# Late norms: feed-forward products on weighted x, gate and up scaled afterwards; y turned by diagonal products and scaled at its copy

**Profiler page.** How to read it: one execution, slowest core, us unless ns; L and a number is a source line. 1 busy time by engine, 2 the same in 40 slices (tenths; PEclk the granted TensorE clock), 3 DMA queues, 4 the chain that set the end, 5 groups by cost and what they waited for, 6 DMA issues and landing times.

```text
span 1609.0 us, 20619 instructions
## 1 busy us (share of the span) xinstructions
PE 1521.0 (95%) x7551; PEld 1283.9 (80%) x7551; DVE 807.3 (50%) x1606; ACT 404.8 (25%) x858; POOL 221.9 (14%) x224
## 2 busy tenths in 40 slices
PE   6998998899899999999999999999899999999996
PEld 5786686788787777777778888888768888888885
DVE  3411796607668768768764300122555545553322
ACT  3121413513434534533533210000211011010002
POOL 1000121002422422422420520000000000000000
PEclk8999898999999999999999999999989999999998
DMA  7102024023442443441535524221303222202301
GB/s 218 53 14 79 13 57 138 14 80 116 125 136 93 140 142 97 141 138 65 154 118 187 170 67 130 79 79 55 103 29 103 79 79 91 92 20 73 126 19 54
DMA packets 159842, 151.43 MB, mean 94 GB/s; under 512 B 12138, under 2 KB 150922, under 8 KB 158234
## 3 DMA queue, kind: packets, MB, share of 16 engines
q1 hardware_dynamic: 152642, 134.28, 27.1%
q0 software_dynamic: 2816, 8.39, 1.8%
q10 hardware_dynamic: 4320, 7.87, 1.7%
HBM read 137.38 MB, written 13.37 MB: 94 GB/s over the span
## 4 chain that ended last, share of the span: by engine, by line
PE 74%; DVE 14%; ACT 4%; issue 3%; DMA 3%; POOL 2%; DVEq 0%; SPq 0%; ACTq 0%; POOLq 0%
PE ps L475 33%; PE ps L1207 24%; PE ps L1223 4%; DVE work L1952 2%; PE ps L795 1%; DVE work L1862 1%; PE ps L945 1%; PE ps L1056 1%; PE ps L1050 1%; DVE ring L1989 1%; DVE work L1984 1%; DVE ring L1979 1%; ACT work L1472 1%; DVE ssm_o L1810 1%; PE ps L828 1%
## 5 line engine op out<-in xcount | busy, mean ns | idle before, releaser
L475 PE MATMUL ps<-xn,ring 128*128 128x260 f32 (+1 forms) x2752 | 634.7, 389 | 5.8 <-ACT work L1344 1.9
L475 PEld LDWEIGHTS ps<-xn,ring 128*128 128x128 f32 (+1 forms) x2752 | 523.2, 192 | 91.7 <-issue 5.0
L475 PE MATMUL ps<-ssm_o,ring 128*128 128x260 f32 x512 | 114.6, 383 | 2.0 <-DMA ring<-in_w_ssm_br 2.0
L475 PEld LDWEIGHTS ps<-ssm_o,ring 128*128 128x128 f32 x512 | 96.4, 190 | 16.7 <-issue 2.3
L1207 PE MATMUL ps<-uT,ring 128*128 128x260 f32 x352 | 84.9, 384 | 0.0
L1947 DVE SCALAR_TENSOR_TENSOR work<-work 128x512 f32<-128x512 f32 x96 | 67.6, 768 | 25.3 <-ACT work L1472 25.3
L1207 PEld LDWEIGHTS ps<-uT,ring 128*128 128x128 f32 x352 | 67.4, 192 | 10.5
L2305 POOL TENSOR_TENSOR ring<-ring 128x512 f32<-128x512 f32 x32 | 41.5, 1305 | 248.6 <-ACT ring L1459 174.1
L1607 ACT ACTIVATE work<-ps 128x260 f32<-128x260 f32 x30 | 11.6, 387 | 194.2 <-PE ps L1207 194.2
L2166 DVE TENSOR_TENSOR work<-ps,work 128x260 f32<-128x260 f32 x30 | 12.9, 429 | 91.0 <-PE ps L1207 91.0
L475 PE MATMUL ps<-uT,ring 128*128 128x260 f32 x256 | 56.9, 383 | 0.4 <-DVE uT L2103 0.4
(11 more groups left out here) (432 smaller groups left out, 2332.0 us busy)
## 6 DMA issues: line engine op xcount, KB each, us to landing
ring<-in_w_in SPq DMA_DIRECT2D x34, 1024.0 KB, 5.3
ring<-in_w_ffn_gate SPq DMA_DIRECT2D x11, 1024.0 KB, 5.2
ring<-in_w_ffn_up SPq DMA_DIRECT2D x11, 1024.0 KB, 5.3
ring<-in_w_in SPq DMA_DIRECT2D x16, 512.0 KB, 8.0
work<-in_state_ssm SPq DMA_DIRECT2D x16, 512.0 KB, 8.0
work<-sample_rows SPq DMA_DIRECT2D x8, 1024.0 KB, 4.7
out<-work SPq DMA_DIRECT2D x16, 512.0 KB, 4.3
ring<-in_w_ssm_br SPq DMA_DIRECT2D x8, 1024.0 KB, 9.4
```

Of the source, the lines that this page charges most:

```text
L475: mm = pe.matmul(ps[0:m, 2 * pair + h, 0:TH], lhs[k], rhs[k][:, h * TH:(h + 1) * TH], start=(k == 0), stop=(k == len(lhs) - 1))
```

**Timings so far.**

| | before |
|---|---|
| time, median of 3 (lowest to highest) | 1608.11 us (1606.71 to 1610.08) |
| profiled execution, its own time / its span | 1610.84 us / 1609.0 us |
| TensorE busy | 1521.0 us, 95% of the span |
| VectorE busy | 807.3 us, 50% |
| ScalarE busy | 404.8 us, 25% |
| GpSimd busy | 221.9 us, 14% |
| TensorE's granted clock, mean | 0.969 |
| chain of waits that ended last | TensorE 74%, VectorE 14%, ScalarE 4%, issue 3%, DMA 3%, GpSimd 2% |

**Task.**

```python
def rmsnorm(x, w):
    xf = x.astype(F32)
    y = xf * lax.rsqrt(jnp.mean(xf * xf, axis=-1, keepdims=True) + EPS)
...
def merge_and_ffn(x, attn_o, ssm_o, ga, gm, w_attn_br, w_ssm_br, w_out, norm2_w, w_ffn_gate, w_ffn_up, w_ffn_down):
    mix = jax.nn.sigmoid(ga) * (attn_o @ w_attn_br) + jax.nn.sigmoid(gm) * (ssm_o @ w_ssm_br)
    x = x + mix @ w_out
    h = rmsnorm(x, norm2_w)
    return x + (jax.nn.silu(h @ w_ffn_gate) * (h @ w_ffn_up)) @ w_ffn_down
...
    y_prompt = rmsnorm(xp, normf_w)
    y_sample = rmsnorm(xs, normf_w)
```

**Patch.** The weight of the second norm is multiplied into `xn` without the norm, during the output projection (`weighted`), and block 4's products read that. The norm is formed after the head of block 4, and every gate block is multiplied by it before the tanh, and the product of gate and sigmoid once more after it, which stands for the factor of up (`scaled`). For y, `xT` itself is the stationary operand against eight diagonal matrices of the last weight, which GpSimd fills (`norm_diag`); the reciprocal root is the scale of the copies out of PSUM, the first half of the channels on ScalarE, the second on VectorE. Two semaphores for page loads are also merged into one (not shown).

```diff
...
         sq2s[0] = sq2s[1] = [sq2[:, 0, :], sq2[:, 1, :]]
         sqsums = [sqsum, sqsum, gate[:, 0, :]]
-        rbcs = [rbc, rbc, gate[:, 1, :]]
+        rbcs = [rbc, ssm_flat[:, 7800:7800 + T]]
+        norm_diag = [ring[:, (2, 5)[k // 4]].rearrange("p k c -> p (k c)")[:, 1536 + (k % 4) * P:1536 + (k % 4 + 1) * P]
+                     for k in range(KT)]
+        Y_BANKS = [(0, 1), (2, 7), (3, 4), (5, 6), (0, 1)]
         raw_flat = raw.rearrange("p i t -> p (i t)")
...
-
-        def rms_pe(pe, i, e):
-            pe.wait_ge(S("squares_added"), 7 * i + 5)
-            sum_squares(pe, e, sqsums[i])
-            spread_norm(pe, e)
         def square(act, i, k, ready=None):
...
             for b in range(4):
-                sp.wait_ge(S("y_ready"), 2 * b + 2)
+                sp.wait_ge(S("y_ready"), b + 1)
+                sp.wait_ge(S("y_ready_2"), b + 1)
                 sp.dma_start(y_prompt[0, b * P:(b + 1) * P, :], ytok[:, b, :]).then_inc(S("stored"), 16)
-            sp.wait_ge(S("y_ready"), 10)
+            sp.wait_ge(S("y_ready"), 5)
+            sp.wait_ge(S("y_ready_2"), 5)
             sp.dma_start(y_sample[:, 0, :], ystok[0:NB, :]).then_inc(S("stored"), 16)
             sp.wait_ge(S("stored"), 12 * 16)
...
                     product_1(q + 1)
                 tail(q, sums=first)
-            rms_pe(pe, 1, NORM2)
             product_1(Q_FFN, ready=("norm_ready", KT))
...
                 product_6(q, sums=first)
                 head(q, sums=first)
+                if first is not None:
+                    pe.wait_ge(S("squares_added"), 7 + 5)
+                    sum_squares(pe, NORM2, sqsums[1])
                 if q + 1 < Q_DOWN:
                     product_1(q + 1)
                 else:
                     product_1(q + 1, m1=10, ready=("hid_ready", 0))
+                if first is not None:
+                    spread_norm(pe, NORM2)
                 tail(q, sums=first)
...
                     product_1(q + 1)
                 tail(q, sums=first)
-            rms_pe(pe, 2, NORMF)
-
+
+            def y_turn(b, k0, k1):
+
+                n = P if b < 4 else NB
+                for k in range(k0, k1):
+                    mm = pe.matmul(ps[0:n, Y_BANKS[b][k // 4], (k % 4) * P:(k % 4 + 1) * P],
+                                   xT[:, k, b * P:b * P + n], norm_diag[k], start=True, stop=True)
+                if k1 == KT:
+                    mm.then_inc(S("y_turned"), 1)
+
+            pe.wait_ge(S("diag_ready"), KT)
+            pe.wait_ge(S("combined"), 5 * (Q_END - 1))
+            pe.wait_ge(S("c11_out"), Q_END - 1)
+            pe.wait_ge(S("res_added"), KT + 6)
+            y_turn(0, 0, 6)
+            y_turn(1, 0, 6)
+            pe.wait_ge(S("res_added"), 2 * KT)
+            y_turn(0, 6, KT)
+            y_turn(1, 6, KT)
+            pe.wait_ge(S("squares_added"), 7 * 2 + 5)
+            sum_squares(pe, NORMF, sqsums[2])
             pe.wait_ge(S("combined"), 5 * Q_END)
             pe.wait_ge(S("c11_out"), Q_END)
-            for b in range(5):
-                n = P if b < 4 else NB
-                if b >= 2:
-                    pe.wait_ge(S("y_ready"), 2 * b - 2)
-                for k in range(KT):
-                    if b == 0:
-                        pe.wait_ge(S("norm_ready"), 2 * KT + k + 1)
-                    mm = pe.transpose(ps[0:n, 2 * (b % 2) + k // 4, (k % 4) * P:(k % 4 + 1) * P],
-                                      xn[:, k, b * P:b * P + n], ident)
-                mm.then_inc(S("y_turned"), 1)
+            y_turn(2, 0, KT)
+            y_turn(3, 0, 4)
+            pe.wait_ge(S("norm_recip"), 2 * NORMF + 2)
+            y_turn(3, 4, KT)
+            pe.wait_ge(S("y_ready"), 1)
+            pe.wait_ge(S("y_ready_2"), 1)
+            y_turn(4, 0, KT)
...
             residual(Q_OUT, 0, 1)
-            root_norm(act, NORM2, D)
-            copy_norm(act, NORM2, rbcs[1])
             for i in range(11):
...
                 if i:
                     act.wait_ge(S("hid_ready"), i)
+                else:
+                    root_norm(act, NORM2, D)
                 copy_1(q + 1, stages)
-                act.wait_ge(S("c11_out"), q + 1)
+                if i == 0:
+                    copy_norm(act, NORM2, rbcs[1])
                 for j in range(2):
-                    act.wait_ge(S("combined"), 5 * q + MADE_C12 + j)
+                    act.wait_ge(S("scaled"), 4 * i + j + 1)
                     if i:
                         act.wait_ge(S("silu_h"), 2 * i - 1 + j)
...
             residual(Q_DOWN, KT, 2)
             root_norm(act, NORMF, D)
-            copy_norm(act, NORMF, rbcs[2])
+            act.wait_ge(S("norm_recip"), 2 * NORMF + 2)
             for b in range(5):
                 n = P if b < 4 else NB
                 dst = ytok[:, b, :] if b < 4 else ystok[0:NB, :]
                 act.wait_ge(S("y_turned"), b + 1)
-                for h in range(2):
-                    act.activation(dst[:, h * 512:(h + 1) * 512], ps[0:n, 2 * (b % 2) + h, :], ACT.Copy).then_inc(S("y_ready"), 1)
+                act.activation(dst[:, 0:512], ps[0:n, Y_BANKS[b][0], :], ACT.Identity,
+                               scale=rt[0:n, b:b + 1]).then_inc(S("y_ready"), 1)
...
                     if q + 1 < Q_END:
                         weight_sums(q + 1)
+                    if u and i == 1:
+                        weighted(u - 1)
                     if u:
                         if u > 1:
...
                         v.wait_ge(S("combined"), 5 * q + MADE_C12 + j)
                         v.tensor_tensor(xT[:, 2 * u + j, :], xT[:, 2 * u + j, :], stages[j], ALU.add).then_inc(S("res_added"), 1)
+                if i == 1:
+                    weighted(3)
                 add_square(v, i, 6)
                 add_square(v, i, 7)
-            residual(Q_OUT, 1)
-            rms_dve(v, 1, NORM2, 8)
-            for m in range(4):
+            def weighted(m):
+
+                for k in (2 * m, 2 * m + 1):
+                    v.wait_ge(S("res_added"), k + 1)
+                    v.tensor_scalar(xn[:, k, :], xT[:, k, :], vec[:, 8 + k:9 + k], None, ALU.mult).then_inc(S("norm_ready"), 1)
                 v.wait_ge(S("norm_ready"), KT + 2 * m + 2)
                 sums(XN_B, XN_T, m, SUMS_XN)
+            residual(Q_OUT, 1)
+
             def hidden(i):
                 q = Q_FFN + 2 * i + 1
                 v.wait_ge(S("c11_out"), q + 1)
-                v.wait_ge(S("silu_h"), 2 * i + 2)
+                v.wait_ge(S("scaled"), 4 * i + 4)
                 for j in range(2):
                     v.wait_ge(S("combined"), 5 * q + MADE_C12 + j)
...
                 if i:
                     hidden(i - 1)
+                if i == 0:
+                    recip_norm(v, NORM2)
                 add_others(q, h)
+                if i == 0:
+                    v.wait_ge(S("norm_copied"), 2 * NORM2 + 2)
+                v.wait_ge(S("c11_out"), q + 1)
+                for j in range(2):
+                    v.wait_ge(S("combined"), 5 * q + MADE_C12 + j)
+                    v.tensor_tensor(h[j], h[j], rbcs[1], ALU.mult).then_inc(S("scaled"), 1)
                 add_u2(q + 1, stages)
                 weight_sums(q + 2)
...
                     v.wait_ge(S("gate_read"), 2 * i + j + 1)
                     v.scalar_tensor_tensor(h[j], gate[:, j, :], 1.0, h[j], ALU.add, ALU.mult).then_inc(S("silu_h"), 1)
+                for j in range(2):
+                    v.wait_ge(S("silu_h"), 2 * i + j + 1)
+                    v.tensor_tensor(h[j], h[j], rbcs[1], ALU.mult).then_inc(S("scaled"), 1)
                 add_others(q + 1, stages)
             hidden(10)
             residual(Q_DOWN, 2)
-            rms_dve(v, 2, NORMF, 16)
+            recip_norm(v, NORMF)
+            v.wait_ge(S("norm_recip"), 2 * NORMF + 2)
+            for b in range(5):
+                n = P if b < 4 else NB
+                dst = ytok[:, b, :] if b < 4 else ystok[0:NB, :]
+                v.wait_ge(S("y_turned"), b + 1)
+                v.tensor_scalar(dst[:, 512:1024], ps[0:n, Y_BANKS[b][1], :], rt[0:n, b:b + 1], None,
+                                ALU.mult).then_inc(S("y_ready_2"), 1)
...
                                              bass.IndirectOffsetOnAxis(gidx[:, c:c + 1], 0)
                                              ).then_inc(S("values_in" if kind else "keys_in"), 16)
+
+            g.wait_ge(S("product_done"), 6 * (Q_DOWN - 1))
+            for k in range(KT):
+                g.tensor_scalar(norm_diag[k], ident, vec[:, 16 + k:17 + k], None, ALU.mult).then_inc(S("diag_ready"), 1)
...
```

More of the change, by code:

```diff
@@ L713, in load_sbr @@
                 load(sp, SBR_SLOTS[it][1], w_block(w_ssm_br, it * 256, k0=D), freed[1])
-            sp.dma_start(pgb32[:], page_table.rearrange("b n -> (b n)").partition_broadcast(P)).then_inc(S("pgb_in"), 16)
+            sp.dma_start(pgb32[:], page_table.rearrange("b n -> (b n)").partition_broadcast(P)).then_inc(S("pages_in"), 16)
             group_io(NG - 1, False, last=True)
```

(2 more changed lines are left out.)

**Effect.** Run time went down by 1.2%.

| | before | after |
|---|---|---|
| time, median (lowest to highest) | 1607.51 us (1606.71 to 1610.08), 4 runs | 1588.54 us (1587.85 to 1588.86), 4 runs |
| ratio after / before | | 0.9879, 95% interval 0.9862 to 0.9896 |
| profiled execution, its own time / its span | 1610.84 / 1609.0 us | 1588.77 / 1587.0 us |
| TensorE busy / VectorE busy | 1521.0 / 807.3 us | 1512.3 / 829.6 us |
| TensorE's granted clock, mean | 0.969 | 0.978 |

The kernel is 19.0 us faster by the medians. The two spans differ by 22.0 us, and 2.9 us of that lie ahead of the late norms, in code that is the same in both but for the merged semaphore: the first product of output block 0 began at 1110.16 us before and at 1107.24 after.

The account below looks back on a forecast made before the run. TensorE was taken to bound the kernel, stopping only at the two late norms. A net gain of 10.4 us at the second norm and 5 at the end, 15.4 together, gave 1593 us, range 1587 to 1602.

Parts of the forecast that it names:

- Where the time is lost (the two late norms): Where the change acts, TensorE bounds the kernel and stops only twice, at the two late norms.
- The gap at the second norm: Last output product to block 4's head end, plus the norm's sums and spreading: 13.7 us in place of 27.0, gain 13.3.
- The price on VectorE: Output blocks: weightings and differences delay the tail's additions, some 2 us in the last block, 0.5 to 1.5 in two before.
- The feed-forward multiplications cost nothing: Feed-forward pairs: four more VectorE multiplications, 2.6 us each pair, covered by a 1.01 us wait and the next block's first product.
- The strongest way to the other side: Rival: multiplications hold up the tail in all 11 pairs, 28.6 us against 15.4 gained, about 1621 us; chance of slower 0.03.
- The end: After the last tail: scaling and later transposes go, turning costs two instructions a tile; last copy near 1600.5 us, 5 sooner.

Follow-up runs that it names:

- the feed-forward half alone: Only the second norm's part of the change put into the kernel before, last norm and turning of y as before: 1598.91 us, ratio 0.9938.
- the y half alone: Only the last norm's part put into the kernel before (products with the diagonal, scale at the copy), second norm as before: 1597.59 us, ratio 0.9927.

**Why the prediction was right in its direction and range, and where its sizes were off.**

The prediction gave 1593 us, 15.4 us faster, from 10.4 us at the second norm and 5 at the end. The kernel gained 19.0. By stretches of the traces the second norm gave 8.5 us and the end 10.6. With the feed-forward half alone the kernel took 1598.91 us and with the y half alone 1597.59, against 1609.13 before. The main cause is that TensorE no longer stands idle while a norm is formed: at the second norm the stretch from the last output product to the end of block 4's head fell from 27.02 to 9.85 us, and at the end the stretch from the last tail to the end of the span fell from 24.47 to 13.86. Three rows of the chain of waits before, which the sizes below rest on (lines 511 and 512 spread the norm, 1301 transposes y):

```profile
1165.63 2.07 PE ps L511 x8
1167.70 0.54 PE ps L512 x2
...
1598.67 3.87 PE ps L1301 x17
```

- **Where the time is lost (the two late norms).** Right. Filling the idle time of the last norm in the kernel before with products on constants kept TensorE's granted clock at 1.00 in place of 0.50, but shortened the way from the last tail to the last store by 2.4 us only, and the time by 0.4 us, within its noise. So at the last norm it was the serial chain, not the clock, that cost most.
- **The gap at the second norm: 9.9 us to the head's end, 13.3 us gained.** The mechanism and the 9.9 were right, it took 9.85 (the forecast's 26 products are instructions, two to a float32 product, and its 0.22 us is for one of them). The gain was 15.1, since the norm's sums and spreading took 2.11 us and not 3.8. Most of the difference is the spreading: its 2.6 us were read from rows at a granted clock of 0.50, and its eight main instructions take 2.07 us there and 0.89 between products at 1.00. The 27.0 us that it is counted from is the shortest of three executions of the same code: with the y half alone it was 29.31 us and with the last norm's idle time filled 28.30, and the clock over the last products was lower there (0.70 and 0.72 against 0.85).
- **The price on VectorE: 2.5 to 3.5 us in the output blocks.** Mis-sized, it was 4.8. The waits themselves were as forecast: the tails of blocks 2 and 3 started 1.0 and 3.1 us later, counted from block 0's first product. What was missed is that behind TensorE's 2.5 us wait ahead of block 3's tail the granted clock was 0.54, so that the tail took 5.45 us in place of 3.76. With products on constants in that wait the tail took 3.76 us at 1.00. But with all turnings of y put behind the norm, a kernel that is the same up to there, it took 3.76 us behind the same empty wait, so 3.1 of the 4.8 us come every time and 1.7 only in some executions. With the weightings moved behind the additions that the tail waits for, the kernel took 1585.93 us and this stretch was as long as before. The Trainium skill, page "TensorE: Matmul & The Clock Gate", section "Part 1: The HAM clock gate (the "warmup" mystery)", says that the array is clocked at 1.2 or 2.4 GHz and that idling brings the lower; the 0.50 and 1.00 of the last norm, left idle and filled, agree, while the tail at 1.00 behind an empty wait shows that a wait of this length does not always bring the lower.
- **The feed-forward multiplications cost nothing.** True of ten of the eleven pairs: the chain of waits has TensorE's products without a break from 1176.16 to 1427.10 us. In the last pair VectorE has three units of weight sums for the down projection to make instead of one, and its addition comes late; TensorE waited 1.20 us there by the trace. With the feed-forward half alone, where GpSimd fills no diagonal matrices at that time, it waited 0.88. The stretch grew by 1.8 us beside the 2.11 of the norm. The strongest way to the other side, a hold-up of 2.6 us in every pair, did not come.
- **The end: last copy near 1600.5 us, 5 us gained.** This step failed, by half: 10.6 us. It took the 0.19 us of a transpose as the pace of a turning instruction, which makes 15.2 us for the 80 of them. They took 9.2, at 0.115 each. The 0.19 is a mean of 25 transposes, of which the first 17 took 0.23 us each at a granted clock of 0.52 and the others ran at 1.00; after the change TensorE comes to the turnings without a pause, at 1.00. The 6 us between the two are about the whole error of 5.6. With all turnings put behind the norm they took 11.62 us and the kernel 1595.51 us: the overlap gives 6.8 of the 10.6 us, 2.4 of them by the clock that it keeps up, and the steps that were taken away (scaling, spreading, its copy) and the copies shared by two engines the other 3.8 together.

The two errors have opposite signs, 1.9 us too much at the second norm and 5.6 too little at the end, so the sum is 3.6 us off; that they cancel in part is luck. The first is no larger than the differences between executions of the same code (2.3 us at the second norm before, 1.7 in block 3's tail after), so only the second is a clear miss.

**What to carry to other kernels.**

A scale that is constant along what a product sums over can be applied to its result, so nothing of the product has to wait for it; look for every wait of TensorE on a norm, and check what the factor costs the engine that applies it, above all whether the work brought forward stands ahead of an addition that TensorE waits for. Price TensorE's instructions from a row at the granted clock that they will run at: a row from behind an idle stretch can be twice too long, and a new wait of 2.5 us cost here its own length and, in two of three traces, half clock on what followed. Compare traces by stretches between the same two events, since code that was not touched can differ by more than a step of the sum, and look at the same stretch in every trace that has it: the untouched second norm took 27.0 to 29.3 us.

**What the runs showed of the hardware that was not expected.**

- In an otherwise dense stretch the same wait of 2.51 us was followed over the next 3.7 us by a granted clock of 0.54 in one execution, 0.64 in another and 1.00 in a third, in kernels that are the same up to there; with a wait of 0.6 us ahead of the same products it stayed at 1.00.
- Instructions of 128 columns took 0.115 us each at a granted clock of 1.00, as products with a diagonal matrix of which each needs two; the transposes that they replace, one instruction a tile, took 0.23 us each at a granted clock of 0.52 (17 in 3.87 us), and 0.13 (16 in 2.07 us) where the clock was kept up. So at full clock turning by plain products costs nearly twice the time of transposes (0.23 against 0.13 us a tile); it paid here because it hides the norm and carries the weight.
- Multiplying x by a weight alone took VectorE 0.48 us (mean of 8), by a weight and a second tensor 0.76 (mean of 8). The Trainium skill, page "VectorE: DVE Perf Modes", section "Mode 2×_2P — use both read ports for one tensor", says that an operation with one tensor in SBUF can read it through both ports even in fp32 while one with two tensors can't; the direction agrees, the ratio here is 1.6.
- While GpSimd filled the diagonal matrices, late in the feed-forward part, four of VectorE's eight weight sums of 512 columns there took 0.74 to 0.78 us; with the feed-forward half alone, which fills none, all eight took 0.68 or 0.69.
